# Two-block decoder at batch 1: 256-token stages store their split operands at 256 tokens per chunk instead of 272

## What was changed

The chunk stride of four buffers.

A helper `packed` views the first (chunks x tokens) values of each partition's row as chunks of 256 tokens. Every writer and every reader of `x_hi`, `x_lo`, `hid_hi` and `hid_lo` in a stage of 256 tokens uses this view; with 272 tokens it is the old layout. The recurrent block's second turn, which reads tokens 16 to 271 of a 272-token input, is unchanged, as is `h`.

```diff
@@ -221,6 +221,11 @@
             cq = xn[:, 2, SEQ:SEQ + 16].rearrange("p (a b) -> p a b", a=2)
 
         ps = ctx.enter_context(nc.psum_tensor("ps", [P, 8, 512], F32))
+
+        def packed(t, tokens):
+
+            flat = t[:, :, :].rearrange("p k t -> p (k t)")
+            return flat[:, 0:t.shape[1] * tokens].rearrange("p (k t) -> p k t", t=tokens)
 
         def tb(name, rows=slice(0, P)):
             a, b = TC[name]
@@ -854,13 +859,13 @@
 
             def ffn(f, nm, tokens):
                 for half in range(2):
-                    turns(up_place(f, half), FT, 8, x_hi[:, :, 0:tokens], x_lo[:, :, 0:tokens], tokens,
+                    turns(up_place(f, half), FT, 8, packed(x_hi, tokens), packed(x_lo, tokens), tokens,
                           normed(nm) if half == 0 else None,
                           {1: lambda: sum_squares(nm, 8, tokens)} if half == 0 else None)
 
                     def hidden(k):
                         pe.wait_ge(hid_ready, FT * (2 * f + half) + k // 2 + 1)
-                    turns(down_place(f, half), 4, 11, hid_hi[:, :, 0:tokens], hid_lo[:, :, 0:tokens], tokens, hidden)
+                    turns(down_place(f, half), 4, 11, packed(hid_hi, tokens), packed(hid_lo, tokens), tokens, hidden)
 
             ffn(0, N_FFN0, T)
 
@@ -896,7 +901,7 @@
                     if k % 2 == 0:
                         pe.wait_ge(sp_ready, count + k // 2 + 1)
                 return at_chunk
-            scan_hi, scan_lo = x_hi[:, :, 0:SEQ], x_lo[:, :, 0:SEQ]
+            scan_hi, scan_lo = packed(x_hi, SEQ), packed(x_lo, SEQ)
             for half in range(2):
                 for i in range(4):
                     if half == 0:
@@ -912,7 +917,7 @@
             ffn(1, N_FFN1, SEQ)
 
 
-            xh2, xl2 = x_hi[:, :, 0:SEQ], x_lo[:, :, 0:SEQ]
+            xh2, xl2 = packed(x_hi, SEQ), packed(x_lo, SEQ)
             for layer in range(2):
                 def scores2(u):
                     m, is_normed, _ = unit_kind(u)
@@ -1122,7 +1127,7 @@
 
             def split(src, blocks, tokens):
                 for b in blocks:
-                    act.activation(x_hi[:, 2 * b:2 * b + 2, 0:tokens], src[:, 2 * b:2 * b + 2, :], ACT.Copy).then_inc(sp_hi, 1)
+                    act.activation(packed(x_hi, tokens)[:, 2 * b:2 * b + 2, :], src[:, 2 * b:2 * b + 2, :], ACT.Copy).then_inc(sp_hi, 1)
 
             def start(place, width, rn=0):
                 for i in range(2):
@@ -1168,7 +1173,7 @@
             def scaled_upper(nm, chunks, gain, tokens):
 
                 for c in chunks:
-                    act.activation(x_hi[:, c, 0:tokens], h[:, c, T - tokens:T], ACT.Copy, scale=gain(c)).then_inc(xhi_made, 1)
+                    act.activation(packed(x_hi, tokens)[:, c, :], h[:, c, T - tokens:T], ACT.Copy, scale=gain(c)).then_inc(xhi_made, 1)
 
             def mix_gain(c):
                 return vc("norm_mix", c)
@@ -1337,7 +1342,7 @@
                                 act.activation(sil[:, :, 0:tokens], sil[:, :, 0:tokens], ACT.Silu).then_inc(sil_made, 1)
                             else:
                                 act.wait_ge(gated_made, base + r + 1)
-                                act.activation(hid_hi[:, bass.ds(2 * r, 2), 0:tokens], gated[:, :, 0:tokens],
+                                act.activation(packed(hid_hi, tokens)[:, bass.ds(2 * r, 2), :], gated[:, :, 0:tokens],
                                                ACT.Copy).then_inc(hidhi_made, 1)
                         return one
                     if half == 0:
@@ -1651,8 +1656,8 @@
             def split(src, blocks, tokens, count):
                 for b in blocks:
                     dve.wait_ge(sp_hi, count + b + 1)
-                    dve.tensor_tensor(x_lo[:, 2 * b:2 * b + 2, 0:tokens], src[:, 2 * b:2 * b + 2, :],
-                                      x_hi[:, 2 * b:2 * b + 2, 0:tokens].bitcast(F32), ALU.subtract).then_inc(sp_ready, 1)
+                    dve.tensor_tensor(packed(x_lo, tokens)[:, 2 * b:2 * b + 2, :], src[:, 2 * b:2 * b + 2, :],
+                                      packed(x_hi, tokens)[:, 2 * b:2 * b + 2, :].bitcast(F32), ALU.subtract).then_inc(sp_ready, 1)
 
             def start(place, width, rn=0):
                 for i in range(2):
@@ -1696,8 +1701,8 @@
                 def scaled_lower(chunks):
                     for c in chunks:
                         dve.wait_ge(xhi_made, nm.hi0 + c + 1)
-                        dve.scalar_tensor_tensor(x_lo[:, c, 0:tokens], h[:, c, T - tokens:T], gain(c),
-                                                 x_hi[:, c, 0:tokens].bitcast(F32), ALU.mult, ALU.subtract).then_inc(x_ready, 1)
+                        dve.scalar_tensor_tensor(packed(x_lo, tokens)[:, c, :], h[:, c, T - tokens:T], gain(c),
+                                                 packed(x_hi, tokens)[:, c, :].bitcast(F32), ALU.mult, ALU.subtract).then_inc(x_ready, 1)
                 for r in range(begin, 1):
                     turn(place, r, width, ro(r), width)
                 with dve.Fori(max(begin, 1), 3) as r:
@@ -1895,8 +1900,8 @@
                                               ALU.mult).then_inc(gated_made, 1)
                             dve.wait_ge(hidhi_made, base + 1 + r)
                             at = bass.ds(2 * r, 2)
-                            dve.tensor_tensor(hid_lo[:, at, 0:tokens], gated[:, :, 0:tokens],
-                                              hid_hi[:, at, 0:tokens].bitcast(F32), ALU.subtract).then_inc(hid_ready, 1)
+                            dve.tensor_tensor(packed(hid_lo, tokens)[:, at, :], gated[:, :, 0:tokens],
+                                              packed(hid_hi, tokens)[:, at, :].bitcast(F32), ALU.subtract).then_inc(hid_ready, 1)
                         return one
                     turns(place, FT, W8, read_out, W11)
                     down = down_place(f, half)
```

## The program it belongs to

```python
def first_block(x, meta_tokens, ...):
    h = jnp.concatenate([meta, x], axis=1)            # 16 + 256 = 272 tokens
    for layer in range(2):
        hn = rms_norm(h, norm_mix[layer])
        mix = mla_mixer(hn, ...) if layer == 0 else rglru_mixer(hn, ...)
        h = h + mix
        h = h + swiglu(rms_norm(h, norm_ffn[layer]), ffn_w_gu[layer], ffn_w_down[layer])
    return rms_norm(h, norm_final)[:, N_META:]        # 256 tokens

def second_block(x, ...):
    for layer in range(2):
        h = rms_norm_2(x, norm_gain[layer])
        proj = jnp.einsum('bsd,dc->bsc', h, w_in[layer])
        ...                                           # four kinds of attention on q, k, v
        y = y * jax.nn.silu(gate)
        x = x + jnp.einsum('bsc,cd->bsd', y, w_out[layer])
    return x
```

## Baseline

| what | value |
|---|---|
| time, median of 3 runs (lowest, highest) | 3152.2 us (3151.22, 3152.9) |
| the profiled execution: its own time, its span | 3153.71 us, 3151.9 us |
| instructions | 60408 |
| granted TensorE clock | 0.999 of full speed |
| DMA, mean rate | 175 GB/s |

### Profiler output for the unedited kernel

The page is one execution under the profiler, slowest core; times in us unless marked ns, Lnnn a source line. Parts: engine busy times, 40 slices in busy tenths (PEclk is TensorE's granted clock), DMA queues, the critical chain, the costliest instruction groups (busy, mean ns, idle before and its releaser), DMA issues.

```text
span 3151.9 us, 60408 instructions
## 1 busy us (share of the span) xinstructions
PE 3132.8 (99%) x25944; PEld 3105.1 (99%) x25944; DVE 1858.2 (59%) x2027; ACT 1604.6 (51%) x2083; POOL 0.2 (0%) x4
## 2 busy tenths in 40 slices
PE   8999999999999999999999999999999999999999
PEld 8999999999999999999999999999999999999999
DVE  6655555445554577765554455547667666656664
ACT  6654433333334366754443344447556655656663
POOL 0000000000000000000000000000000000000000
PEclk9999999999999999999999999999999999999999
DMA  7335555645556555555565555656556556655654
GB/s 228 120 125 173 174 175 175 198 158 174 173 173 202 155 178 175 178 188 187 187 207 184 166 187 187 210 168 168 168 163 177 170 162 187 176 171 167 172 158 146
DMA packets 530768, 551.10 MB, mean 175 GB/s; under 512 B 15296, under 2 KB 524352, under 8 KB 529472
## 3 DMA queue, kind: packets, MB, share of 16 engines
q1 hardware_dynamic: 530624, 549.00, 55.8%
HBM read 541.56 MB, written 2.10 MB: 172 GB/s over the span
## 4 chain that ended last, share of the span: by engine, by line
PE 97%; ACT 1%; DVE 1%; issue 0%; DMA 0%; SPq 0%; ACTq 0%; DVEq 0%
PE ps L640 89%; PE ps L707 2%; PE ps L1062 1%; PE ps L976 1%; PE ps L775 1%; PE ps L967 0%; PE ps L984 0%; PE ps L943 0%; PE ps L883 0%; PE ps L780 0%; PE ps L806 0%; PE ps L939 0%; PE ps L816 0%; PE ps L977 0%; ACT w_hi L1090 0%
## 5 line engine op out<-in xcount | busy, mean ns | idle before, releaser
L640 PE MATMUL ps<-x_hi,w_hi 128*128 128x256 f32 (+1 forms) x5840 | 1653.1, 283 | 11.7 <-DVE w_lo L1741 10.5
L640 PE MATMUL ps<-x_lo,w_hi 128*128 128x256 f32 (+1 forms) x5840 | 1651.8, 283 | 0.0
L640 PE MATMUL ps<-x_hi,w_lo 128*128 128x256 f32 (+1 forms) x5840 | 1647.3, 282 | 0.0
L640 PEld LDWEIGHTS ps<-x_hi,w_hi 128*128 128x128 f32 x5840 | 1100.5, 188 | 18.0 <-issue 14.9
L640 PEld LDWEIGHTS ps<-x_lo,w_hi 128*128 128x128 f32 x5840 | 1098.3, 188 | 0.9
L640 PEld LDWEIGHTS ps<-x_hi,w_lo 128*128 128x128 f32 x5840 | 1098.7, 188 | 0.0
L1606 DVE TENSOR_TENSOR w_lo<-raw,w_hi 128x1024 fp32r<-128x1024 f32 (+3 forms) x496 | 651.2, 1314 | 574.5 <-ACT w_hi L1097 574.2
L1097 ACT ACTIVATE w_hi<-raw 128x1024 fp32r<-128x1024 f32 (+3 forms) x496 | 560.3, 1131 | 706.2 <-PE ps L640 686.7
L1600 DVE TENSOR_TENSOR w_lo<-raw,w_hi 128x1024 fp32r<-128x1024 f32 (+2 forms) x496 | 595.5, 1202 | 488.4 <-ACT w_hi L1090 483.9
L1090 ACT ACTIVATE w_hi<-raw 128x1024 fp32r<-128x1024 f32 (+2 forms) x496 | 513.4, 1037 | 384.2 <-PE ps L640 379.9
L640 PE MATMUL ps<-hid_hi,w_lo 128*128 128x272 f32 (+1 forms) x1408 | 401.0, 285 | 0.0
(11 more groups left out here) (291 smaller groups left out, 2276.7 us busy)
## 6 DMA issues: line engine op xcount, KB each, us to landing
raw<-ffn_w_gu_dram SPq DMA_DIRECT2D x176, 1024.0 KB, 5.1
raw<-w_in_dram SPq DMA_DIRECT2D x128, 1024.0 KB, 5.5
raw<-ffn_w_down_dram SPq DMA_DIRECT2D x64, 1408.0 KB, 6.5
raw<-w_out_dram SPq DMA_DIRECT2D x32, 1024.0 KB, 5.4
raw<-lru_w_in_dram SPq DMA_DIRECT2D x24, 1024.0 KB, 5.5
raw<-mla_w_o_dram SPq DMA_DIRECT2D x16, 1024.0 KB, 5.3
raw<-lru_w_o_dram SPq DMA_DIRECT2D x16, 1024.0 KB, 5.4
raw<-lru_y_gates_dram SPq DMA_DIRECT2D x8, 1280.0 KB, 5.6
```

The source lines that it names most:

```text
L640: mm = pe.matmul(out, l, r, start=first and k == 0 and i == 0, stop=last and k == kn - 1 and i == 2)
```

## Timing with the edit

Change in run time: +0.94%.

The changed kernel takes 3182.0 us (median of 4 runs, 3181.68 to 3182.99) against 3152.55 us for the kernel before: a ratio of 1.0094, 95% interval 1.0081 to 1.0106. It is slower by 29.5 us, outside the predicted range of 3142 to 3160 us.

What follows compares the result with a forecast made beforehand. The prediction took TensorE, busy for 99% of the span, to bound the kernel. No gain per matmul left 3152 us less 0, perhaps 1 us less for splits; it predicted 3152 us, between 3142 and 3160.

Steps and rivals of the forecast that it cites:

- TensorE bounds the kernel and only the spacing of its starts counts: Whole kernel: TensorE is busy 99% of the span, so a change is worth what it does to matmul spacing.
- addresses alone change, not counts, shapes or waits: Stages of 256 tokens: chunk k begins at 1,024k bytes instead of 1,088k; instruction counts, shapes, waits and order stay.
- so the gain is nil: About 14,400 matmuls reading a repacked operand: each gains nothing, so 3152 us less 0; within 0.2% had chance 0.65.
- The step that failed: Second block's output projection: packed `head_hl` at 118.3 ns per matmul against 117.5 unpacked showed what the chunk's stride is worth.
- The way to the slower side: If packing causes the 0.8 ns, 14,400 matmuls lose about 12 us, giving 3164 us; slower had chance 0.15.
- may meet fewer conflicts with the other engines' writes: Chunk starts at multiples of 1,024 bytes: 1 ns less per matmul would give 3138 us; faster had chance 0.20.
- the splits of the input between stages: Splits that TensorE waits on between stages: perhaps 1 us less.

## Afterwards

### Why the prediction was wrong

The forecast was no change, 3152 us; the change costs 29.5 us (3182.0 us). The main cause: packing puts every chunk of the input at the same distance from the weights that TensorE reads beside it, 0 modulo 256 bytes, and at that distance a matmul of 256 columns starts every 120.0 ns, where the old stride of 1,088 bytes ran through four distances and averaged 116.95 ns (both in an up projection of the second feed-forward). That it is the distance, and neither the stride nor the place, is shown by three kernels that differ from the changed one by an offset: with the weights (and what is allocated behind them) moved by 64 bytes it takes 3131.0 us, with the input alone moved by 192 bytes 3129.1 us, with both moved by 64 bytes 3182.7 us.

- That TensorE bounds the kernel and only the spacing of its starts counts: right. The span grew by 28.0 us and TensorE's busy time by 29.6 us.
- That addresses alone change, not counts, shapes or waits: right, and the conclusion "so the gain is nil" was the error. A matmul's spacing was taken as a function of its columns. The trace of the kernel before had the opposite in it: in the timeline of an up projection the starts come 117.8 ns apart in two of every four chunks and 113.3 ns at the end of the fourth, with the same 256 columns.
- The step that failed: the spacing of the packed buffer `head_hl` (2.84 us for 24 matmuls against 2.82 us for the unpacked input) was read as the price of packing. `head_hl`, the separate buffer for chunks 0 to 3 of the second block's output projection, is packed, but its distance from the weights is not 0: the buffers between the two add up to 208 bytes modulo 256 (224 if each is rounded up to 32 bytes). It shares the stride with the change and not the distance. In the changed kernel's timeline the same stretch of `head_hl` still takes 2.84 us, while the input's stretch beside it went from 2.82 to 2.87 us:

```profile
2619.34 0.40 PE L645 MATMUL ps<-head_hl,w_hi 128*128 128x256 f32 x2
...
2622.18 0.28 PE L645 MATMUL ps<-x_hi,w_hi 128*128 128x256 f32 x1
...
2625.05 0.40 PE L645 MATMUL ps<-head_hl,w_hi 128*128 128x256 f32 x2
```

- The way to the slower side that was named (0.8 ns on each of 14,400 matmuls, 12 us, 3164 us) had the right sign by luck. Its cause, the packing itself, is not what costs: packed the same way but with the input 192 bytes further on, the kernel takes 3129.1 us. Of those matmuls the 12,288 that read the input lost 2.6 ns each on average (32.5 us, the difference between the changed kernel and one with the activations packed alone, 3149.5 us), and the 2,112 that read the activations gained 1.1 ns each. The activations begin elsewhere modulo 256 bytes, so packing fixed other distances for them; no run tried other offsets of theirs.
- That packed starts "may meet fewer conflicts with the other engines' writes": wrong partner. The spacing is 120.0 ns chunk after chunk, while VectorE is busy for 54% and ScalarE for 41% of an up projection's window of 200 us; the partner is TensorE's own second stream, the weights.
- That the sum is less by perhaps 1 us for the splits of the input between stages: no run shows it. VectorE was busy for 1859.3 us after and 1858.2 before, ScalarE for 1604.2 and 1604.6.

The Trainium skill, page "SBUF — State Buffer", in its section "A bandwidth-pool intuition that's wrong (but worth ruling out)", gives TensorE a second, independent read port for the weight loads; in these runs moving only the weights by 64 bytes changed the pace of the matmuls from 120.0 to 113.3 ns in an up projection, so for the two operands read here the measurement decides against full independence. The Trainium skill, page "TensorE: Matmul & The Clock Gate", section "Back-to-back issue gap", has 262 cycles for a lone matmul of 256 columns and no term for addresses; 262 cycles at 2.4 GHz, an estimate by that page, would be 109.2 ns, and the traces, in a stream with a weight load for each matmul, show 113.3 to 120.0 ns.

What stays open: why a distance of 192 settles at 113.3 ns in one stretch and at 117.9 ns in another, and a distance of 64 as well. In an up projection the spacing is held from its first weight slots to its end, over some 2,000 matmuls, so an unbroken stretch seems to take up one of two rhythms at its start. That is an argument from the traces; no run was made for it. It would fit that the four times of the kernel with the input moved by 192 bytes lie up to 11 us apart (3120.95 to 3131.97 us), where those of the changed kernel lie within 1.3 us. What in the hardware sets the period of 256 bytes was not tried either.

### What to carry to other kernels

Where TensorE is full, the place of a streamed operand relative to the weights read beside it is worth up to 1.7% here: from 3129 to 3182 us by offsets of 64 to 192 bytes with the same instructions. A stride of 1,088 bytes against weights at 1,024 averages over four distances; equal strides pick a single distance for every chunk. So when a layout is made round, try a few offsets of one operand and read the number of matmuls in a fixed window, in more than one stage, since at two of the four distances the stages differed. And a buffer that stands in for a changed one in a trace must share what may matter, its address relative to its partners included, not the property alone that the change names.

### What the runs showed of the hardware that was not expected

- Spacing of 256-column matmuls in float32r, each with a weight load of 128 columns, at the full granted clock, by the distance of the streamed operand from the weights modulo 256 bytes: 120.0 ns at 0, 117.8 at 64, 118.7 at 128, 113.3 at 192 in the second up projection; in the first, 117.9 at 192. At 64 a weight slot of the second block ran at 113.2 ns, so 64 and 192 share two spacings. In the kernel before the pattern repeats every 256 bytes of distance.
- The rhythm is exact and lasts: at distance 0, 351 of the 352 chunks of the stage take 0.72 us. At distance 192 the two up projections of one run hold 1,700 and 1,767 matmuls in 200 us.
- Where the weights are streamed and the input is loaded in their place, in two weight slots per unit of the second block, the distance counts as well: 48 such matmuls of one slot took 5.67 us before, 5.75 us at distance 0 and 5.47 us with the input moved by 64 bytes.
